# Projection columns in three groups over five PSUM banks, the rotation's half swap by a transfer, the norm stage joined to the projection stage, and output passes a step apart

**Profiler page.** One profiled execution on the slowest core, in us unless ns is written; L12 is line 12 of the kernel. 1 busy time (PEld: TensorE's weight loads), 2 busy tenths in 40 slices (PEclk: granted clock), 3 DMA queues, 4 the chain that ended last, 5 costly groups with the idle time before them and its releaser, 6 DMA issues. The chain is left out here.

```text
span 1326.9 us, 18561 instructions; the slowest of 8 cores (1306.2 to 1326.9 us)
## 1 busy us (share of the span) xinstructions
PE 1008.7 (76%) x6239; PEld 492.5 (37%) x6239; DVE 485.2 (37%) x1167; ACT 372.6 (28%) x672; POOL 243.0 (18%) x271
## 2 busy tenths in 40 slices
PE   1333328988988998787999999963788878879884
PEld 0222213433443443233454544421444333334442
DVE  2554003543444444644343330002643333332333
ACT  3552001102211112131111224422554334333440
POOL 0000014542342443221004555110000000000000
PEclk9999768998998988788999999985899989899998
DMA  6544445753553464333436877519990101101111
GB/s 193 190 163 127 80 94 147 191 143 96 143 143 88 127 151 105 87 96 53 81 64 94 113 107 104 77 11 67 158 146 14 65 33 65 33 12 53 64 64 64
DMA packets 57384, 129.53 MB, mean 98 GB/s; under 512 B 8966, under 2 KB 36502, under 8 KB 52002
## 3 DMA queue, kind: packets, MB, share of 16 engines
q0 software_dynamic: 37440, 82.91, 33.7%
q1 hardware_dynamic: 19854, 45.45, 11.4%
HBM read 162.26 MB, written 15.26 MB: 134 GB/s over the span
## 5 line engine op out<-in xcount | busy, mean ns | idle before, releaser
L913 PE MATMUL ps<-hT_own,wt 128*128 128x512 bf16 x848 | 214.4, 380 | 12.3 <-ACT kf L931 5.0
L909 PE MATMUL ps<-hT_own,wt 128*128 128x512 bf16 x848 | 207.7, 401 | 19.4 <-DMA idxA<-ptrepd 19.4
L1542 ACT ACTIVATE PT<-ps 128x512 bf16<-128x512 f32 x212 | 126.0, 597 | 202.7 <-PE ps L1682 120.9
L596 POOL DMA_INDIRECT ct<-cache,idxA x128 | 134.4, 1050 | 226.6 <-DVE prod L1193 187.2
L915 PE MATMUL ps<-hTx,wt 128*128 128x20 bf16 x848 | 146.7, 173 | 0.0
L909 PEld LDWEIGHTS ps<-hT_own,wt 128*128 128x128 bf16 x848 | 85.5, 103 | 127.2 <-issue 45.5
L913 PEld LDWEIGHTS ps<-hT_own,wt 128*128 128x128 bf16 x848 | 82.1, 97 | 119.8 <-issue 21.6
L281 PE MATMUL ps<-identb,hb 128*128 128x128 bf16 (+1 forms) x304 | 34.1, 302 | 95.0 <-DVE hb L251 95.0
L1193 DVE TENSOR_TENSOR prod<-ct,arep 128x512 bf16<-128x512 f32 x128 | 80.9, 686 | 47.5 <-PE ps L698 31.5
L1731 PE MATMUL ps<-hT_own,hT_oth 128*128 128x512 bf16 x256 | 76.2, 412 | 21.3 <-DVE xo L1597 20.0
L1693 PE MATMUL ps<-Vt,PT 128*128 128x129 bf16 x864 | 87.9, 227 | 0.0
(11 more groups left out here) (329 smaller groups left out, 1186.4 us busy)
## 6 DMA issues: line engine op xcount, KB each, us to landing
wt<-win_t POOLq DMA_DIRECT2D x53, 512.0 KB
xs<-xall SPq DMA_DIRECT2D x16, 1024.0 KB, 5.0
xo<-xall SPq DMA_DIRECT2D x8, 1024.0 KB, 4.8
y_own<-xo SPq DMA_DIRECT2D x8, 1024.0 KB, 3.8
xs<-wm_t POOLq DMA_DIRECT2D x4, 1024.0 KB, 8.5
kv_own<-ost SPq DMA_DIRECT2D x16, 256.0 KB
hT_own<-wo_t POOLq DMA_DIRECT2D x2, 2048.0 KB, 80.0
wo<-wo_t POOLq DMA_DIRECT2D x2, 2048.0 KB, 102.7
```

The source lines that it names most:

```text
L596: pool.indirect_dma_start(out=ct[r % NR][:], out_offset=None, in_=cache2, in_offset=bass.IndirectOffsetOnAxis(ap=idxA[:, r:r + 1], axis=0) ...
L909: pe.matmul(ps[b0][:, :], lhsT=wt[ws][:, k, :], rhs=hT[half][:, k, 0:512], start=k == 0, stop=k == 15)
L913: ins = pe.matmul(ps[b1][:, :], lhsT=wt[ws][:, k, :], rhs=hT[half][:, k, 512:1024], start=k == 0, stop=k == 15)
L1542: act.activation(out=PT[i % 4][:], in_=ps[4 + i % 2][:, :], func=AF.Exp, scale=SCALE).then_inc(exp_done, 1)
```

**Old kernel.**

| | us |
|---|---|
| three runs | 1325.58 median (1324.57 to 1334.89) |
| profiled execution | 1327.97 |
| its span on the slowest core (core 7) | 1326.9 |
| spans of the eight cores | 1306.2 to 1326.9 |
| norm stage, up to the first projection matmul | 0 to 204.0 |
| projection stage | 204.0 to 883.6 |
| attention stage with its start | 883.6 to 1326.9 |

**Computes.**

```python
h = rms_norm(x, norm_g)                        # x: (tokens, 2048)
c_h, c_b, c_c, c_g, q, n_g, b_g, kv6, m_q, m_g = split_cols(h @ w_in)
y_a = silu(c_g) * short_conv(c_h, c_b, c_c)    # 512 channels
q_rot = rope(q, pos)                           # rotates the first 32 of 128 dims
k_sel, k_win = rope(kv6[2], pos), rope(kv6[4], pos)
o = gated sum of compressed, selected and sliding attention (8 heads, 2 KV groups)
o_m = attention over 256 memory tokens         # their k, v: rms_norm(mem) @ w_mem_kv
y = rms_norm(x + concat(y_a, silu(n_g) * o, silu(m_g) * o_m) @ w_out)
# rope: x1, x2 = dims 0:16, 16:32 -> x1*cos - x2*sin, x2*cos + x1*sin
```

**Modification.** Six edits. (1) The extra rows stand behind the own tokens in `hT_own`, an own pass is three column groups of 384, 384 and 276, an other pass two of 512, and all groups take banks 0 to 4 in turn; a group waits only for the group five before it, and ACT and DVE read out each group as it ends. (2) The two row halves of a rotated block are swapped by two transfers that ACT issues on its own queue; DVE then does three operations over all columns. (3) The barrier behind the norm stage is gone; its buffers are placed in tensors of the later stages; there are four `xs` buffers; the memory tiles stand in the middle of the loop and their 8 products between the last 8 tiles; constants and the first two weight blocks are loaded during the loop. (4) `neg` is loaded there too. (5) The conv-state stores and the copy of `cwin` come after the first output store on SP's queue. (6) The plan of output passes ends a step's share where a pass ends, and the last four output passes take banks 6 and 7 in turn.

```diff
@@ projection passes, PE
+        for i, p in enumerate(P):
+            g_first.append(len(G))
+            G += [(i, 0, 384), (i, 384, 384), (i, 768, 256 + NX)] if p[4] == 0 else [(i, 0, 512), (i, 512, 512)]
+            g_last.append(len(G) - 1)
-                    if i >= 2:
-                        wait_evac(pe, i - 2)
-                    for k in range(16):
-                        pe.matmul(ps[b0][:, :], lhsT=wt[ws][:, k, :], rhs=hT[half][:, k, 0:512], start=k == 0, stop=k == 15)
-                    if half == 0 and i >= 1:
-                        wait_evac(pe, i - 1)
...
+                    for n, bank, c0, nc_, own in groups(i):
+                        if n >= 5:
+                            wait_group(pe, n - 5)
+                        src = hT_own if half == 0 else mixedT
+                        for k in range(16):
+                            ins = pe.matmul(ps[bank][:, 0:nc_], lhsT=wt[ws][:, k, :], rhs=src[:, k, c0:c0 + nc_], start=k == 0, stop=k == 15)
@@ rotation, PE, ACT and DVE
-            def rope_mm(i, K):
-                for c, (c0, n) in enumerate(chunks(P[i])):
-                    wait_bank(use_at[(i, "rope", c)])
-                    pe.matmul(ps[6][0:32, 0:n], lhsT=pmf[:, :], rhs=K[0:32, c0:c0 + n], start=True, stop=True).then_inc(use_mm, 1)
+            def swap(i, K):
+
+                wait_evac(act, i)
+                act.wait_ge(rot_done, n_rot[i])
+                n = 1024 + (NX if P[i][4] == 0 else 0)
+                act.dma_start(out=chf[0:16, 0:n], in_=K[16:32, 0:n]).then_inc(swp_in, 16)
+                act.dma_start(out=chf[16:32, 0:n], in_=K[0:16, 0:n]).then_inc(swp_in, 16)
...
+                dve.wait_ge(swp_in, 32 * (n_rot[i] + 1))
                 dv(dve.tensor_tensor(out=K[0:32, 0:ncols], in0=K[0:32, 0:ncols], in1=cosS[0:32, t0:t0 + ncols], op=ALU.mult))
-                wait_use_read(dve, u)
+                dv(dve.tensor_tensor(out=chf[0:32, 0:ncols], in0=chf[0:32, 0:ncols], in1=sinS[0:32, t0:t0 + ncols], op=ALU.mult))
@@ norm stage
+        TL = list(range(8)) + [16, 17, 18] + list(range(8, 16))
+        M0 = TL.index(18) + 1
+                m = n - M0
+                if m >= 0:
+                    act.wait_ge(mem_mm, m + 1)
+                    if m >= 4:
+                        act.wait_ge(mst_out[m % 4], 16)
+                    act.activation(out=mst[m % 4], in_=ps[m % 4][:, 0:256], func=AF.Copy).then_inc(mst_rdy, 1)
...
+                if m >= 0:
+                    dve.wait_ge(mst_rdy, m + 1)
+                    cg, mt = m // 2, m % 2
+                    if cg < 2:
+                        dve.tensor_copy(mkb[m % 4], ps[m % 4][:, 0:256]).then_inc(mkb_rdy, 1)
...
-        nc.all_engine_barrier()
-        e0.close()
@@ attention stage
                     if c == 3:
                         late[i + 5].append(("norm", s))
+                    quota = 0
+        def proj_bank(s, c):
+
+            return 6 + c % 2 if s == 7 else 6
-            pool.dma_start(out=neg[:], in_=negd).then_inc(neg_in, 16)
-                        if 4 * n + c > 0:
-                            pe.wait_ge(y_add, 4 * n + c)
+                        if 4 * n + c > 0 and (s != 7 or c != 1):
+                            pe.wait_ge(y_add, 4 * n + c - (1 if s == 7 and c > 1 else 0))
```

More of the change, by code:

```diff
@@ L459, in epilogue_uses @@
             kind, a0, a1, half = p[1:]
-            if rotated[i] and kind == "kv":
-                for c in range(len(chunks(p))):
-                    use((i, "rope", c), 6, "dve")
             if is_v[i]:
@@ L1504, in stage2_sp @@
                 sp.dma_start(out=xo[n % 2][:rows_of(s), :], in_=xall[s * 128:(s + 1) * 128, :] if s < 8 else xext[16:20, :]).then_inc(xo_in[n % 2], 16)
+                if n == 2:
+                    with nc.allow_non_contiguous_dma(reason="tiny transposed conv-state store"):
+                        for cb_ in range(4):
+                            sp.dma_start(out=conv_p[:, cb_ * 128:(cb_ + 1) * 128].rearrange("j p -> p j"), in_=cvo[:, 0, cb_, :]).then_inc(c_out, 16)
+                            sp.dma_start(out=conv_s[:, cb_ * 128:(cb_ + 1) * 128].rearrange("j p -> p j"), in_=cvo[:, 1, cb_, :]).then_inc(c_out, 16)
+                    sp.dma_start(out=win_s[0:508, :], in_=cwin[4:512, :]).then_inc(c_out, 16)
             store(7)
```

489 lines of the change are left out of this document (246 added, 243 removed).

**After the run.** Faster: a run takes 11.8% less time than it did.

| | before | changed |
|---|---|---|
| runs | 1328.17 us (1324.57 to 1334.89) | 1175.19 us (1165.94 to 1178.82) |
| ratio | | 0.8816 (0.8779 to 0.8853) |
| profiled execution, span of the slowest core | 1327.97, 1326.9 (core 7) | 1165.94, 1164.8 (core 1) |
| a second measurement (e9 below) | 1332.49 | 1164.08, ratio 0.8723 (0.8687 to 0.8759) |

What follows compares the result with a forecast made beforehand. Bounds: norm-stage tile loop and tail, TensorE in plain passes, a three-engine loop in rotated passes, a landing then TensorE's VectorE waits in attention. Terms sum to 200.4 us off 1327.97, giving 1127.6, hence 1125 us median; range 1098 to 1180.

Steps and rivals of the forecast that it cites:

- Norm stage: Stage before the projection: first projection matmul at 146.5 instead of 204.0 us, a gain of 57.5 us, bounds 42 and 71.
- Rotated q passes: Q passes with rotation: the engine loop shortens from 14.7 to 10 us, saving 34 us, plus 2.4 counted under other terms.
- L = 3: Assumed landing time in us of the swap transfer in rotated passes, taken near two earlier landings of 2.2 and 3.7 us.
- Rival (a): Rotated passes: the swap lands late, L 7 us, each of 16 passes paying 3.5 more; 1181 us, chance 0.10.
- Rival (b): Rotated passes: the loop doesn't shorten because ScalarE, which now also issues, is the real holder; 1170 us, chance 0.06.
- Rotated K/V passes: The two rotated K/V stretches: 79.5 instead of 120.2 us, a gain of 39.5 us after 1.2 counted elsewhere.
- Passes 33 and 34: Two passes after the rotated q passes: 20.5 instead of 27.6 us, a gain of 7 us (2 to 9).
- Plain passes: Projection passes without rotation: 16 us (14 to 18) from folding in the 20 columns; waits before second halves separately 6 us.
- Start of the attention stage: Entry to attention: the 26.17 us wait for `neg` goes, with 0.7 more of issue; gain 27 us (24 to 28).
- Output passes and tail: Attention stage: 10 us (4 to 12) from 20 borders between output passes, 3.4 us from the last three borders.
- Rival (d): Stretches that TensorE fills: denser TensorE is granted clock 0.82, costing 143 us; 1268 us, chance 0.03.
- Rival (e): Rotated passes: the swap queues as `neg` did, L 26, making the kernel slower than before; 1493 us, chance 0.02.

Runs made afterwards that it cites:

- e9: The changed kernel measured again with nothing changed, beside the kernel before: 1164.08 us, ratio 0.8723 to the kernel before.
- e1: Changed kernel, with the norm stage's memory weights, tables, constants and first projection weights issued only after given tiles are scaled: 1160.69 us, ratio 0.8696 to the kernel before.
- e5: Changed kernel, with one sixteenth of the weights loaded for the eight Q blocks: 1171.17 us, ratio 0.8702 to the kernel before.
- e2: Changed kernel, with ScalarE reading out and issuing the swap first, finishing each pass one pass later: 1147.78 us, ratio 0.8576 to the kernel before.
- e4: Changed kernel, with the swap done by a permutation matrix on TensorE again, no transfer: median 1302.78 us, lowest 1231.88, no ratio given.
- e3: Changed kernel, with the picking cut off VectorE's preparation of the selection and done one pass later: 1156.12 us, ratio 0.8651 to the kernel before.
- e11: Kernel with three edits (later loads, later finishing, later picking), with the passes after the last rotation reordered: 1126.09 us, 0.8444 of the kernel before; without reordering 0.8422.
- e6: Changed kernel, with `neg` loaded at the attention stage's start again, stores and window copy still moved: 1185.64 us, ratio 0.8862 to the kernel before.
- e7: Changed kernel, with the plan again allowed to end one output pass and begin the next in one step: 1191.60 us, ratio 0.8867 to the kernel before.

**Why the prediction was right in direction and its saving 47 us too large.**

- **Norm stage, mis-sized: 45.9 for 57.5.** The step "I take 27.5 (23.4 if nothing collides, 32 if the first tile waits behind all of it)" looked only at the first tile; tiles two, five, six and seven were late too, and the twelfth, at which the forecast has 83, stood at 92.79. "The fourth `xs` buffer only removes late loads" failed: the loads that the change adds made late ones. e1 shows 9.6 of the missing 11.6 on core 7. The last eight tiles' pitch (forecast 8.3) held: from 92.79 to 151.32 on core 7 are seven intervals of 8.36. From the last transposes to the projection it took 6.8 us instead of 5.5.
- **Rotated q passes, mis-sized: 27.9 for 36.4.** The step is "I take L = 3, near both". It is 3.7 to 5.5 here, and 4.3 in the mean over all cores, on five of which the stretch is 2 to 5 us shorter than on core 7 and misses by that much less; the two nearest rows of before were of transfers with other sources and one issue each. Two us in each turn that the loop sets would be more than the 8.5 missing, but the loop doesn't set every pass (pass 25 took 8.15 us, 390.62 to 398.77). e5 shows that the weight load is at most 0.4 of it in the mean; what the rest of the landing consists of is open. Rival (a), L = 7, was the direction of the miss; of its reason, pieces of other transfers ahead, only that much is shown. Rival (b), that ScalarE is the real holder, was in part true: e2 takes 2.9 us a loop away by ScalarE's order alone, which the forecast had taken as given ("the 3.9 us up to the cast's end"). That rival's "4.5 between the scores and the last addition" reads 5.7 by the earlier trace rows (517.58 to 523.29); no term uses it.
- **Rotated K/V passes, mis-sized: 35.7 for 40.7.** The same L, 2.4 to 6.3 here, where the term itself gave 2.5 us less for L = 3.7; e2 takes 13.3 us out of these stretches (84.5 to 71.2), more than the 5.0 missing, with ScalarE's order, as the step "ScalarE holds the next block's read-out until it has cast this one's K" had said.
- **Passes 33 and 34, wrong: -3.2 for 7.** The step "with the ring of banks and the shorter loop I expect 20.5" overlooked that VectorE's preparation, 12 us behind the last rotation, sets them. The timelines show the waits for it, and in e4, with the swap back on TensorE, they take 27.1 to 27.8 us again. e3 wins 3 us there; e3 and e11 show that the wait moves from waiter to waiter.
- **Plain passes, right: 20.5 for 18.4.** Passes 35 to 64 have TensorE busy in 236.60 of 236.60 us.
- **Start of the attention stage, right in size: 27.8 for 27.** The forecast did not say which of the two moves gives it; on core 7 e6 gives 18 for the moved stores and copy and 8 for the early load. The term is core 7's: before, cores 1, 3, 4 and 6 needed only 15.0 to 17.4 us from the last projection work to the first product, where core 7 needed 30.7. That is luck in so far as the forecast used the slowest core's trace alone and the slowest core was one with a late `neg`. The output weights landed 60.9 us after issue instead of 102.7, so the far bound of 33 us of waiting did not come.
- **Output passes and tail, right: 14.8 for 13.4**, with TensorE's waits at 16.3 us, under the 28 named. By e7 the first of the two terms is nearer to 13 than to 10.
- **Rival (d), less clock, didn't come:** 1.00 over 236.6 us with TensorE filled on core 7, and 0.99 to 1.00 on all eight cores from 600 to 740 us. (The forecast's "on all cores" was not in the earlier trace rows, which are of core 7.) The limit that the Trainium skill ("TensorE: Matmul & The Clock Gate", Part 1) states for three or more dense cores of a die is not seen in that stretch. Rival (e) was far off: the longest landing that VectorE waited for on core 7 was 6.3 us from the second issue (244.74 to 251.07).
- **From execution to median:** the forecast put the profiled execution 2.4 us above the median. This time it was the fastest of its runs, 6 below the middle value 1171.57 and 9 below the median. Nothing in the trace of before bears on that.

**What to carry to other kernels.**

Loads that are issued early because their buffers are free still compete with the load that an engine is waiting for now: give them the order of their first use, with a wait on progress if the queue has no other brake. Where a loop runs over several engines, write down what each does between two turns; work that nobody in the loop needs belongs behind the instruction that the loop waits for, and moving it there (e2) gave more than any other of the edits tried on top of the change. Read a stage on all cores before putting its time down to a cause: the core that was slowest before need not be an ordinary one. A stage that is made faster arrives sooner at the next serial chain, so a gain that is forecast for passes behind it needs that chain's length first.

**What the runs showed of the hardware that I had not expected.**

- A 65 KB transfer from SBUF to SBUF by ScalarE's queue, two in a row, is usable 2.4 to 6.3 us after the second issue on core 7; with the weight loads nearly gone still 3.9 in the mean of its q passes. The issues cost ScalarE 0.51 and 0.60 us, where SyncE's in the earlier trace rows cost 0.41.
- On cores 0 and 1 of the changed kernel's profiled execution VectorE, in part with ScalarE and GpSimd, waits in the projection stage for an event that no instruction of the core explains (core 1: 5.25 us before 428.72, 5.51 before 441.30, 9.97 before 626.71). e9 shows none on core 1, and before shows none on cores 0 and 1, but some on cores 2, 4 and 5. Core 1's q stretch took 103.8 us and passes 35 to 64 245, and it was the slowest core. What it is stays open.
- The same 64 KB load of `neg` landed on core 7 after 26.17 us among the tiny stores, 32.1 among the loads of the norm stage, 8.5 in e1 and 7.7 in e6, and on the eight cores of before after 10.4 to 26.2: its size does not decide.
